# A decoder layer: sample rounds of the mixer in two row strips, and the memory norm moved inside the output tiles

### What is the reference?

```python
# mixer: S_t = exp(dt_t a) S_{t-1} + dt_t x_t B_t^T, y_t = S_t C_t, in chunks
states = jnp.einsum("bcjgn,bcjgrp->bcgrpn", bc, decay_to_end[..., None] * xdt)
chunk_decay = jnp.exp(cs[:, :, -1, :]).reshape(b, c, g, r)
def step(s, inp):
    st, dec = inp
    return s * dec[..., None, None] + st, s
...
# memory: keys and values of the 256 memory tokens of the prompt
mem = _rmsnorm(mem_prompt, mem_norm_w) @ w_mem_kv      # (256, 1024) x (1024, 2048)
# each branch: merged += sigmoid(gate) * (branch @ w_out)
```

### Which lines change?

In the mixer, the decay matmul takes a stationary of 128 rows (ones above, zeros below) in place of 64 rows. A sample round takes sequences r and r + 4, each on its own 32 rows and in its own bank, in place of sequences 2r and 2r + 1 on 64 rows in one bank; the wait for the round before stands later. The memory norm is no longer a stage: its parts are called between the output tiles of the samples' attention. The memory buffers lie elsewhere. For the 16 memory tiles GpSimd only rounds, and VectorE makes the low part. The sample values of the memory (`vc`) of the first head are loaded in four pieces between the tiles. The transposes of the values move between the first two query tiles, with a bank each, and the wait for the store moves behind the memory attention. Four ends of stage go.

```diff
@@ pe_chunk
-            rounds = G * 4 + max(s - 2, 0)
-            if rounds:
-                pe.wait_ge(n_free, rounds)
...
             pe.wait_ge(rb_ready, n + 1)
+            rounds = G * 4 + max(s - 2, 0)
+            if rounds:
+                pe.wait_ge(n_free, rounds)
...
-                pe.matmul(per_head(psE[:, 0:GH * m]), cs_lhs[0:64, 0:P], cs_rhs[0:64, :, 0:m], start=True, stop=True)
+                pe.matmul(per_head(psE[:, 0:GH * m]), ones_top[:], cs_rhs[:, :, 0:m], start=True, stop=True)
@@ pe_round
-            for b in (2 * r, 2 * r + 1):
-                mm = pe.matmul(psA[:, (b % 2) * 256:(b % 2) * 256 + 256], bm[:, b, :], xds[:], start=True, stop=True)
+            for half in range(2):
+                rows = slice(half * 32, half * 32 + 32)
+                mm = pe.matmul(psLE[:, half, 0:256], bm[rows, half * 4 + r, :], xds[rows, :], start=True, stop=True)
@@ dve_round
-            sv = st_in[:, 2 * r:2 * r + 2, :].rearrange("p b q -> p (b q)")
-            dve.tensor_tensor(sv, sv, psA[:], ALU.add).then_inc(n_free, 1)
+            sv = st_in[:].rearrange("p (f r) q -> p f r q", f=2)[:, :, r, :]
+            dve.tensor_tensor(sv, sv, psLE[:, :, 0:256], ALU.add).then_inc(n_free, 1)
@@ pe_s
             for m in range(KT):
                 pe_dense(pe, slot(n_late1, m), y_hi, y_lo)
+                if m == 2:
+                    pe_mem_sum(pe)
@@ act_s
             act.wait_ge(b_ylo, NB)
+            act_mem_norm(act)
@@ dve_s, after output tile i
+                if i == 1:
+                    dve_mem_sum(dve)
+                elif i == 2:
+                    dve_mem_mean(dve)
+                elif i in (3, 4):
+                    dve_mem_parts(dve, link, (i - 3) * 4, (i - 2) * 4)
+                elif i >= 6:
+                    dve_mem_weight(dve, n_mem + i - 6)
@@ memory stage
+        def dve_mem_weight(dve, n):
+            dve.wait_ge(w_hi_done, n + 1)
+            par = n % 2
+            dve.tensor_tensor(w_lo[:, par, :], w_raw[:, par, :], w_hi[:, par, :].bitcast(F32), ALU.subtract).then_inc(w_split[par], 1)
         def pe_mem(pe):
-            pe_dense(pe, slot(n_mem, 1), y_hi, y_lo, width=MEM)
-            with pe.Fori(1, KT) as i:
-                for u in range(2):
-                    pe_dense(pe, slot(n_mem, u, i, 2), y_hi, y_lo, width=MEM)
+            pe.wait_ge(mem_lo_ready, mem_done + KT)
+            for m in range(2 * KT):
+                pe_dense(pe, slot(n_mem, m), mem_hi, mem_lo, width=MEM)
...
+                if m % 3 == 1 and m < 12:
+                    q = m // 3
+                    at = slice(q * 2 * 2 * MEM, (q + 1) * 2 * 2 * MEM)
+                    act.dma_start(vc[:, q * 2:q * 2 + 2], io["mem_v"][0:P, at].rearrange("p (b k t) -> p b k t", b=2, k=2)).then_inc(vc_in, 16)
...
-            act.wait_ge(memkv_out, 32)
@@ pe_h
-            for u in range(2):
-                ahead(0, u, (0, KT))
+            ahead(0, 0, (0, KT))
+            pe_mem_turns(pe)
+            ahead(0, 1, (0, KT))
+            pe.wait_ge(vmt_copied, 4)
@@ gpsimd
+        def split_high(pool, i, par):
+            pool.wait_ge(dense_full[par], from_one(i))
+            pool.wait_ge(w_landed[par], i * 16 + 16)
+            pool.sem_inc(w_taken, 1)
+            pool.tensor_scalar(w_hi[:, par, :], w_raw[:, par, :], 1.0, 1.0, ALU.mult, ALU.mult).then_inc(w_hi_done, 1)
...
-            stream(pool, split, n_gate1 + 1 + NB, n_tiles)
+            stream(pool, split, n_gate1 + 1 + NB, n_mem)
+            stream(pool, split_high, n_mem, n_mem + 2 * KT)
+            stream(pool, split, n_mem + 2 * KT, n_tiles)
```

More of the change, by code:

```diff
@@ L356, in build_program @@
         eye_r, late_p, late_s = ss("eye_r", [P, P], F32R), ss("late_p", [P, P], F32R), ss("late_s", [TS, TS], F32R)
+        ones_top = ss("ones_top", [P, P], F32R)
         sel = ss("sel", [P, HEADS])
@@ L842, in dve_decay @@
                 dve.wait_ge(yo_full, G + 1)
-            for b in (2 * r, 2 * r + 1):
+            for b in (r, r + 4):
                 at = (CH + b) * HEADS + G * GH
@@ L960, in dve_dt @@
             dve.tensor_copy(eye_r[:], ident)
+            dve.tensor_copy(ones_top[0:64, :], ones[0:64, :])
+            dve.tensor_scalar(ones_top[64:P, :], ones[64:P, :], 0.0, None, ALU.mult)
             dve.tensor_scalar(late_p[:], c_("upto_p"), 1.0, -NEG, ALU.subtract, ALU.mult)
@@ L1456, in build_program @@
         sa("apart_s", [P, 112])
-        pages = [None] + [sa(f"pages{c}", [P, 4, 2 * 256]) for c in range(1, DEEP)]
+        pages = [None] + [sa(f"pages{c}", [P, 4, 2 * 256]) for c in (1, 2)]
         gates1 = sa("gates1", [P, KT, T])
+        pages += [sa(f"pages{c}", [P, 4, 2 * 256]) for c in (3, 4)]
         ptab = sa("ptab", [1, NB * NPG], mybir.dt.int32)
@@ L1783, in build_program @@
         mk = ExitStack()
+        stage_sb(mk, "apart_m", [P, 2744])
+        mem_hi, mem_lo = (stage_sb(mk, f"mem_{k}", [P, KT, MEM], F32R) for k in ("hi", "lo"))
         memx = stage_sb(mk, "memx", [P, KT, MEM])
-        vmt = stage_sb(mk, "vmt", [P, KT, MEM])
+        mk.close()
+        vmt = memx
         mem_in, memkv_out = sem("mem_in"), sem("memkv_out")
-        normm = norm_stage("normm", memx, "memn", y_hi, y_lo, width=MEM, ready={0: ((mem_in, 16),)})
-        mk.close()
+        mem_sq_ready, mem_sq_used, mem_sum, mem_mean, mem_root, mem_t_ready, mem_hi_ready = norm_sems
@@ L1789, in build_program @@
+        mem_lo_ready = norm_lo
+        mem_norms = norm_count[0]
+        mem_done = mem_norms * KT
+        norm_count[0] += 1
         n_mem = take(2 * KT)
-        mem_ready = (norm_lo, (norm_count[0] - 1) * KT + 1)
         vmt_full, vmt_copied = sem("vmt_full"), sem("vmt_copied")
-        def pe_mem(pe):
-            pe_dense(pe, slot(n_mem, 1), y_hi, y_lo, width=MEM)
-            with pe.Fori(1, KT) as i:
-                for u in range(2):
-                    pe_dense(pe, slot(n_mem, u, i, 2), y_hi, y_lo, width=MEM)
-            for par in range(2):
-                pe.wait_ge(dense_free[par], (n_mem + 2 * KT) // 2 if (n_mem % 2 == 0) else (n_mem + 2 * KT + 1 - par) // 2)
+        mem_sq, mem_t = vc[:, 0, :, :], vc[:, 1, :, :]
@@ new lines, in build_program, with pe_mem_sum, act_mem_norm @@
+        mem_acc, mem_rs = vc[:, 2, 0, :], vc[:, 2, 1, :]
+        def pe_mem_sum(pe):
+            pe.wait_ge(mem_sq_used, mem_done + KT)
+            pe.matmul(psL[:, 0:MEM], ones, mem_acc[:], start=True, stop=True).then_inc(mem_sum, 1)
+        def act_mem_norm(act):
+            act.dma_start(memx[:], io["mem_t"]).then_inc(mem_in, 16)
+            load_head(act, 0, kc, io["mem_kt"], kc_in)
+            act.wait_ge(mem_in, 16)
+            for k in range(KT):
+                if k >= 2:
+                    act.wait_ge(mem_sq_used, mem_done + k - 1)
+                act.activation(mem_sq[:, k % 2, :], memx[:, k, :], ACT.Square).then_inc(mem_sq_ready, 1)
+            act.wait_ge(mem_mean, mem_norms + 1)
+            act.activation(mem_rs[:], mem_rs[:], ACT.Sqrt).then_inc(mem_root, 1)
+            for k in range(KT):
+                act.wait_ge(mem_t_ready, mem_done + k + 1)
+                act.activation(mem_hi[:, k, :], mem_t[:, k % 2, :], ACT.Copy).then_inc(mem_hi_ready, 1)
@@ new lines, in dve_mem_sum, with dve_mem_mean @@
+        def dve_mem_sum(dve):
+            for k in range(KT):
+                dve.wait_ge(mem_sq_ready, mem_done + k + 1)
+                if k == 0:
+                    dve.tensor_copy(mem_acc[:], mem_sq[:, 0, :]).then_inc(mem_sq_used, 1)
+                else:
+                    dve.tensor_tensor(mem_acc[:], mem_acc[:], mem_sq[:, k % 2, :], ALU.add).then_inc(mem_sq_used, 1)
+                dve.wait_ge(mem_sq_used, mem_done + k + 1)
+        def dve_mem_mean(dve):
+            dve.wait_ge(mem_sum, mem_norms + 1)
+            dve.tensor_scalar(mem_rs[:], psL[:, 0:MEM], 1.0 / D, EPS, ALU.mult, ALU.add).then_inc(mem_mean, 1)
@@ new lines, in dve_mem_parts @@
+        def dve_mem_parts(dve, link, first, end):
+            if first == 0:
+                dve.wait_ge(mem_in, 16)
+                dve.wait_ge(mem_root, mem_norms + 1)
+                link(dve.reciprocal(mem_rs[:], mem_rs[:]))
+            for k in range(first, end + 1):
+                if k < end:
+                    dve.scalar_tensor_tensor(mem_t[:, k % 2, :], memx[:, k, :], f_("memn", k), mem_rs[:],
+                                             ALU.mult, ALU.mult).then_inc(mem_t_ready, 1)
+                if k > first:
+                    dve.wait_ge(mem_hi_ready, mem_done + k)
+                    dve.tensor_tensor(mem_lo[:, k - 1, :], mem_t[:, (k - 1) % 2, :], mem_hi[:, k - 1, :].bitcast(F32),
+                                      ALU.subtract).then_inc(mem_lo_ready, 1)
+                    dve.wait_ge(mem_lo_ready, mem_done + k)
@@ new lines, in dve_mem_weight, with pe_mem_turns @@
+        def dve_mem_weight(dve, n):
+            dve.wait_ge(w_hi_done, n + 1)
+            par = n % 2
```

(45 more changed lines are left out.)

### Where does the old version spend its time?

How to read it: one execution, slowest core, us unless ns; L and a number is a source line. 1 busy time by engine, 2 the same in 40 slices (tenths; PEclk the granted TensorE clock), 3 DMA queues, 4 the chain that set the end, 5 groups by cost and what they waited for, 6 DMA issues and landing times.

```text
span 1934.0 us, 36126 instructions
## 1 busy us (share of the span) xinstructions
PE 1784.1 (92%) x13854; PEld 1625.8 (84%) x13854; DVE 907.4 (47%) x1533; ACT 609.2 (32%) x1642; POOL 973.2 (50%) x1149
## 2 busy tenths in 40 slices
PE   3999999999999998998998787989987999999986
PEld 3888888899888998775777777779986999999985
DVE  6765676541764323664664401221135662563454
ACT  3444444422444200554442101320013330341231
POOL 3543343445433465221554494326644886786773
PEclk9999999999999999998999899999988999999998
DMA  3112212213123223112896234522231222222222
GB/s 143 64 55 100 92 51 95 90 66 117 50 92 100 88 78 109 44 44 93 281 304 234 73 120 158 185 105 79 88 109 45 82 83 88 77 88 78 86 77 90
DMA packets 53036, 198.33 MB, mean 103 GB/s; under 512 B 6306, under 2 KB 7331, under 8 KB 49059
## 3 DMA queue, kind: packets, MB, share of 16 engines
q1 hardware_dynamic: 41042, 131.62, 20.7%
q10 hardware_dynamic: 7056, 49.03, 6.8%
q0 software_dynamic: 4800, 15.73, 2.4%
HBM read 180.43 MB, written 15.92 MB: 102 GB/s over the span
## 4 chain that ended last, share of the span: by engine, by line
PE 81%; DVE 7%; DMA 4%; ACT 3%; POOL 3%; issue 2%; POOLq 0%; DVEq 0%; ACTq 0%; PEldq 0%; SPq 0%; PEld 0%
PE dps L220 62%; POOL w_lo L2304 2%; DMA w_raw<-wstream_dram 2%; PE psA L507 1%; DMA pages<-kv_pages_dram 1%; PE psLE L1549 1%; PE psY L1297 1%; PE psY L521 1%; PE psY L458 1%; PE psY L475 1%; PE psLE L448 1%; PE psY L1572 1%; PE psLE L1919 1%; PE psA L438 1%; PE psLE L1881 1%
## 5 line engine op out<-in xcount | busy, mean ns | idle before, releaser
L2304 POOL TENSOR_TENSOR w_lo<-w_raw,w_hi 128x256 fp32r<-128x256 f32 x868 | 705.7, 843 | 18.1
L2300 POOL TENSOR_SCALAR w_hi<-w_raw 128x1024 fp32r<-128x1024 f32 x217 | 235.2, 1084 | 829.1 <-PE dps L220 814.0
L220 PE MATMUL dps<-xn_hi,w_hi 128*128 128x288 f32 x2320 | 517.8, 305 | 45.6 <-DVE xn_lo L309 20.0
L220 PE MATMUL dps<-xn_hi,w_lo 128*128 128x288 f32 x2320 | 503.7, 299 | 0.0
L220 PE MATMUL dps<-xn_lo,w_hi 128*128 128x288 f32 x2320 | 503.4, 299 | 0.0
L220 PEld LDWEIGHTS dps<-xn_hi,w_hi 128*128 128x128 f32 x2320 | 382.5, 193 | 78.7 <-issue 67.2
L220 PEld LDWEIGHTS dps<-xn_lo,w_hi 128*128 128x128 f32 x2320 | 381.4, 193 | 0.0
L220 PEld LDWEIGHTS dps<-xn_hi,w_lo 128*128 128x128 f32 x2320 | 380.3, 192 | 0.0
L220 PE MATMUL dps<-y_hi,w_hi 128*128 128x288 f32 (+1 forms) x992 | 226.7, 300 | 22.7 <-POOL w_lo L2304 18.0
L220 PE MATMUL dps<-y_lo,w_hi 128*128 128x288 f32 (+1 forms) x992 | 223.1, 296 | 0.0
L220 PE MATMUL dps<-y_hi,w_lo 128*128 128x288 f32 (+1 forms) x992 | 222.8, 296 | 0.0
(11 more groups left out here) (342 smaller groups left out, 2203.2 us busy)
## 6 DMA issues: line engine op xcount, KB each, us to landing
w_raw<-wstream_dram SPq DMA_DIRECT2D x217, 512.0 KB, 3.3
pages<-kv_pages_dram SPq DMA_DIRECT2D x68, 256.0 KB, 4.1
pages<-kv_pages_dram POOLq DMA_DIRECT2D x60, 256.0 KB, 4.1
st_in<-state_t_dram ACTq DMA_DIRECT2D x8, 1024.0 KB, 5.0
ssm_s_dram<-st_in ACTq DMA_DIRECT2D x8, 1024.0 KB, 5.8
kc<-mem_kt_dram ACTq DMA_DIRECT2D x4, 2048.0 KB, 9.1
vc<-mem_v_dram ACTq DMA_DIRECT2D x4, 2048.0 KB, 8.3
x_t<-x_t_dram ACTq DMA_DIRECT2D x2, 1152.0 KB, 7.5
```

Of the source, the lines that this page charges most:

```text
L220: mm = pe.matmul(dps[:, par, b, 0:cw], w, a[:, k, c0:c0 + cw], start=(k == 0 and j == 0), stop=(k == nk - 1 and j == 2))
L2300: pool.tensor_scalar(w_hi[:, par, :], w_raw[:, par, :], 1.0, 1.0, ALU.mult, ALU.mult).then_inc(w_hi_done, 1)
L2304: ins = pool.tensor_tensor(w_lo[:, par, at], w_raw[:, par, at], w_hi[:, par, at].bitcast(F32), ALU.subtract)
```

### What were the times without the change?

| | before |
|---|---|
| median of 3 runs | 1937.3 us |
| profiled execution | 1935.65 us, span 1934.0 us |
| TensorE busy | 1784.1 us, 92% |
| VectorE busy | 907.4 us, 47% |
| ScalarE busy | 609.2 us, 32% |
| GpSimd busy | 973.2 us, 50% |
| mean granted TensorE clock | 0.968 of full speed |
| chain of work that ended last | TensorE 81%, VectorE 7%, DMA 4%, GpSimd 3%, ScalarE 3% |

### What was predicted before the run?

Where the change acts, TensorE was taken to bound the mixer and the splitting of the weights the memory stage. Savings of 12 us (rounds) and 33 us (memory) summed to 45, so 1892 us, range 1874 to 1910.

### Did it help?

Change in run time: -2.9%.

| | before | after |
|---|---|---|
| median (4 runs each) | 1936.55 us | 1880.58 us (1879.06 to 1882.17) |
| ratio | | 0.9707, 95% interval 0.9690 to 0.9725 |
| profiled execution's span | 1934.0 us | 1880.4 us |
| TensorE busy | 1784.1 us | 1754.6 us |
| GpSimd busy | 973.2 us | 951.6 us |

The change saves 56 us. The forecast was 1892 us, a saving of 45, with a range of 1874 to 1910.

A forecast was written before the change was run, and what follows sets the result against it.

The forecast's parts named there:

- The sample rounds: Mixer: two matmuls side by side on different strips cut a round from 1.06 to about 0.55 us; 12 us counted, 16 at most.
- The full stationary of the decay matmul: Mixer: the 128-row stationary streams the same columns as the 64-row one, so nothing was counted for it.
- The wait moved behind the transposes: Mixer: the later place of the wait for the round before was counted as worth nothing.
- The memory stage: From output tiles to query tiles: 87.4 us falls to 54, sixteen tiles 52 and turns of the values 2; 33 us saved.
- the 3.2 taken from a row of the chain: Memory stage: TensorE itself needs 3.2 us a tile, 6.4 for two, so sixteen tiles take 52 us.
- A buffer's round: Memory stage: load, rounding and VectorE's low part take some 6.1 us with waits, just under TensorE's 6.4 for two tiles.
- the 2 us counted for the transposes of the values: Memory stage: the turns of the values add 2 us to the 52 us of the sixteen tiles, making 54.
- The norm inside the output tiles: Before the memory tiles: the norm, during which TensorE stood, lies inside the output tiles after; no separate size given.
- both mixer terms: Mixer: the decay matmul's full stationary and the wait moved behind the transposes, each counted as nothing.
- The strongest way to end slower: Mixer: shared banks and VectorE's added work cost over 1.5 us a chunk, 60 against 45 saved: 1952 us; chance slower 0.03.

### Why the direction and the range were right, and the size was short

In what follows, "at the full clock" stands for the span times the mean granted clock of a run, which counts a microsecond at the lower level (1.2 GHz) as half of one at 2.4 GHz.

The main cause of the 56 us: about half is the mixer, in which TensorE's rounds and small matmuls take less time, and half the memory stage, from which the norm, the wait for a store and GpSimd's slow low part are gone. With the mixer's part alone the kernel took 1909.16 us, 26 us under the kernel before; the rest of the change brings it to 1880.58, 31 us by the ratios. The forecast had 12 and 33 us for the two, so it is the mixer that was sized wrong. That the time still fell inside the range is in part luck, as the last point of the list shows.

- **The sample rounds (forecast 12 us): right.** Two matmuls on different 32-row strips run side by side: a round takes 0.63 us on the chain where it took 1.06. Their four weight loads, 0.18 us each, take 0.30 us together where four took 0.73 before. With both matmuls on 64 rows in the same new banks the round took 1.06 again and the kernel 11.6 us more (8.4 at the full clock). The Trainium skill, "TensorEngine Tiling (Array Packing)", section "Key Properties", says that different tiles can load weights and multiply in parallel. The trace agrees, with these loads. The forecast halved the whole 1.06; but TensorE's weight loads stand idle about 0.17 us ahead of a round in both kernels. Taking some 0.2 us off as the price of the change of rows (an estimate from the next point), the remaining 0.86 halves to 0.43, and with the 0.2 that makes the 0.63 measured.
- **The full stationary of the decay matmul (forecast nothing, since it streams the same columns): wrong, and the largest miss.** The columns are the same, but a 64-row matmul among 128-row ones costs 0.43 us in place of 0.23, and so does the 128-row matmul behind it: in the kernel before, its weight load stands idle first, 5.9 us in all, and after the same load runs under the matmul ahead of it. Issued twice over, the second 64-row matmul took 0.23 us, so the change of the row count is what costs, about 0.2 us at each. The Trainium skill, in the same section of "TensorEngine Tiling (Array Packing)", says that changing the tiling mode drains TensorE; the trace agrees, with the 0.2 us. Over 32 chunks, 24 of them of 512 columns, the span at the full clock is 11.6 us shorter without it; in time, taking the full stationary back cost 2.7 us, which the noise does not tell from nothing.
- **The wait moved behind the transposes (forecast nothing): worth something at the full clock, not shown in time.** With it put back, TensorE waited for VectorE's addition 14 times, 11.1 us, in place of 7 times, 3.5 us. At the full clock the kernel was 9.3 us longer, with runs 7 us apart; in time 3.9 us, within the noise. The kernel before waited only 4.3 us with the wait in the old place, which suggests that the move mostly keeps the shorter mixer from bringing new waits; it was not tried alone there. It is possible because the rounds no longer write the bank of the transposes.
- **The memory stage (forecast 33 us): right in size.** It went from 87.4 to 55.5 us. With GpSimd making the low part again, the kernel took 14.5 us more, and the stage itself 12.7. Three terms in it were off and nearly cancelled. TensorE was busy some 49 us with the 16 tiles, 3.1 each, near the 3.2 taken from a row of the chain. But it stood 6.6 us, which the forecast did not have: 5.5 for VectorE's low part, and 1.1 for GpSimd's low part of the first query tile. A buffer's round, forecast at 6.1 us, took that at first and then 7.0 to 8.1, since the load of a weight tile, 3.4 us at first, rose to 4.3 to 5.4 in three rounds; in each of these a piece of the sample values was being loaded in the same time, but no run left the pieces out. And the 2 us counted for the transposes of the values do not lie in the stage: they come behind the first query tile.
- **The norm inside the output tiles (forecast: hidden): not wholly.** TensorE waited 2.5 us for VectorE's sum of squares of the norm. The output tiles end 23.7 us earlier than before, though the samples' attention ended 26.1 us earlier.
- **What was gained and not kept.** The sum left out both mixer terms, 11.6 and 9.3 us at the full clock, and was yet only 11 us short, because the time kept less than the full clock shows. The mixer was 29.9 us shorter at its end, but 3.8 us were lost up to the samples' attention, 2.5 in the output tiles and 2.0 behind the queries. The first goes with the clock: from the end of the mixer's last dense tiles (728 us before, 698 after) to the last of the prompt's attention, stretches of 173 us before and 177 us after for the same 1,153 recorded matmuls, the granted clock was 0.97 and 0.94.

The strongest way to end slower, over 1.5 us of new waiting in each of the 40 chunks, did not come about: in the whole mixer TensorE waits 3.5 us for the addition, against 4.3 us before.

What stays open: how much each mixer term is worth in time. Taken back alone, the full stationary and the moved wait cost 2.7 and 3.9 us in the ratio, which the noise of 5 to 7 us does not tell from nothing; those two kernels were granted a higher clock (0.973 to 0.979 and 0.972 to 0.980, against 0.970 to 0.971). At the full clock the three terms come to 11.6 + 9.3 + 8.4 = 29.3 us, and the mixer's part alone to 28.0, so they add up there, within the few microseconds of these means, although the wait's share depends on the shorter rounds. Why the clock differs between the kernels was not tried.

### What carries over to other kernels?

Look in the chain at a matmul with fewer rows than its neighbours: if it and the one behind it take longer than their columns ask for, fill its rows with zeros in the stationary; here that took 11.6 us off the span at the full clock, and how much of it the time keeps was not shown. Small matmuls with short contractions are worth placing on different row strips (here each also wrote its own bank; one bank for both was not tried), and where that frees a bank, check which waits can be moved behind work that needs only the other bank. When variants of a kernel that TensorE bounds are compared, put the mean granted clock beside the time: 0.005 of it is nearly 10 us in 1,900, as much as one of the savings looked for here.

### What did the hardware show that was not expected?

The granted clock differs between kernels that differ in a few instructions, and where the full stationary or the moved wait was undone, a higher clock took back most of the cost. In the mixer each group of heads ends in a run of 20 recorded single-column matmuls, 2.3 us long. In some groups the clock falls to its lower level (1.2 GHz) at the end of that run or just behind it, for a short stretch, and in others it does not. The chain of the kernel after, the ends of its first two groups:

```profile
148.05 2.32 PE psY L523 x20
...
151.50 4.00 PE dps L220 x30
...
208.03 2.68 PE psY L523 x20
...
212.84 5.74 PE dps L220 x30
```

The 30 matmuls behind the first run take 4.00 us and those behind the second 5.74, for the same work. With the wait of a round put back ahead of the transposes, no fall is seen from 200 to 500 us. The windows of the kernel after (stretch, us, TensorE busy, granted clock, DMA share, GB/s):

```profile
200.00:300.00 100.00, 99.48 (x746) 0.95 0.29 95
300.00:400.00 100.00, 98.98 (x756) 0.98 0.24 80
400.00:500.00 100.00, 99.51 (x760) 0.98 0.27 86
```

The same windows with the wait put back:

```profile
200.00:300.00 100.00, 98.41 (x774) 1.00 0.29 96
300.00:400.00 100.00, 96.82 (x750) 1.00 0.23 78
400.00:500.00 100.00, 98.41 (x764) 1.00 0.26 86
```

The second kernel is the less busy of the two, 96.8 to 98.4 us in 100 against 99.0 to 99.5, and has the higher clock. So in these two profiles the busier TensorE was not granted more.

A change of the row count between two matmuls costs about 0.2 us, as much as 512 columns at the full clock. One 64-row matmul among 128-row ones pays it twice, before itself and behind.
